# Moving TensorE filler work in a fused two-block kernel: gate products, projection pieces and three warm-up spots

## What was changed

Five things are changed. The table `FILL` gives layer 0's attention two steps instead of three after units 3 and 4, and three instead of two after units 12 and 13, so 32 steps in all by unit 13 as before. One `warm(1)` ahead of the first scores of layer 0 and one between the two transposes of the second mix half are gone (the helper is renamed and loops over the tiles). In layers 2 and 3 the last two steps of gate tile 0 move from the `cum` products behind the `"r"` inversion to the `("Z", 2)` hook within it; the loop that drains `first_gate` behind it then finds nothing left. The eight steps of gate tile 1 within the `"g"` inversion move: one to the point ahead of the first base product, one each to `("Z", 2)` and `("X", 2)`, and one each away from `("Y", 0)`, `("Z", 0)` and `("Y", 1)`.

```diff
--- before.py
+++ after.py
@@ -180,7 +180,7 @@
 RINGS = {"short": (0, 1, 2, 3, 4, 5), "five": (0, 1, 2, 3, 4), "hold": (5,), "long": (6, 7), "unit": (0, 1, 2, 3), "fill": (4, 5)}
 UNITS = ([("sel", h) for h in range(8)] + [("win", h) for h in range(8)] + [("diff0", h) for h in range(4)] + [("diff1", h) for h in range(4)],
          [("moba", h) for h in range(16)])
-FILL = ({**{i: 3 if i in (3, 4, 10, 11) else 2 for i in range(14)}, 14: 4, 15: 4, 16: 4, 17: 4, 21: 3, 22: 3, 23: 2, 24: 2, 25: 2},
+FILL = ({**{i: 2 if i < 10 else 3 for i in range(14)}, 14: 4, 15: 4, 16: 4, 17: 4, 21: 3, 22: 3, 23: 2, 24: 2, 25: 2},
         {**{i: 5 for i in range(6)}, 6: 2, 7: 4, 8: 4, 9: 4, 10: 4, 12: 3, 13: 2, 14: 3, 15: 2, 16: 2, 17: 2})
 PIECE_AT = ({3: 0, 7: 1, 11: 2, 13: 3, 15: 4, 17: 5}, {1: 0, 3: 1, 4: 2, 6: 3, 8: 4, 10: 5})
 HALF_AT = (20, 12)
@@ -590,10 +590,11 @@
                             used(("out", L, n))
                         yield
 
-            def mix_part(L, half, t, ring):
-
-                transposes(("mixT", L, t, half), [view(R, MIX(L) + t * D + (4 * half + i) * P, (1, P)) for i in range(4)], "v",
-                           [at("mix_half_ready", L, half, t)], ring)
+            def mix_half(L, half, ring):
+
+                for t in range(T):
+                    transposes(("mixT", L, t, half), [view(R, MIX(L) + t * D + (4 * half + i) * P, (1, P)) for i in range(4)], "v",
+                               [at("mix_half_ready", L, half, t)], ring)
 
             def attention(L, scores, values, dense, extra):
 
@@ -616,8 +617,7 @@
                     if L == 1 and i == HALF_AT[L]:
                         pe.wait_ge(*at("bank_read_by_scalar", "OT", 1))
                     if L == 0 and i == HALF_AT[L]:
-                        for t in range(T):
-                            mix_part(L, 0, t, "unit")
+                        mix_half(L, 0, "unit")
                     if L == 0 and i == HALF_AT[L] + 1:
                         pe.wait_ge(*at("bank_read_by_scalar", "mixT", L, T - 1, 0))
                     fill(i)
@@ -662,10 +662,7 @@
                     pass
                 if L == 0:
                     warm(4)
-                    for t in range(T):
-                        mix_part(L, 1, t, "short")
-                        if t == 0:
-                            warm(1)
+                    mix_half(L, 1, "short")
                     pe.wait_ge(*at("bank_read_by_scalar", "mixT", L, T - 1, 1))
                 else:
                     pe.wait_ge(*at("bank_read_by_scalar", "OT", 3))
@@ -1046,7 +1042,7 @@
                         for t in range(T):
                             transposes(("cT", L, t), [view(R, LOW + t * 376 + 24, (1, P)), view(R, LOW + t * 376 + 152, (1, 64)),
                                                       view(R, LOW + t * 376 + 216, (1, P))], "a", [at("latents_ready", L)])
-                    elif (what, n) not in (("Y", 2), ("Z", 2)):
+                    elif (what, n) != ("Y", 2):
                         for _ in range(2):
                             next(first_gate, None)
                 first_gate = late_gate(L, 0, "long")
@@ -1064,6 +1060,8 @@
                     if n == 0:
                         for _ in filler:
                             pass
+                        for _ in first_gate:
+                            pass
                         decay_group(0)
                     else:
                         b = open_(("cum", L))
@@ -1072,7 +1070,6 @@
                                 mm(view(ps, b + t * 24 + d * 6, (1, 6)), cc(C_TRI + d * P, P), view(sm, GG + t * 12 + d * 6, (1, 6)),
                                    start=True, stop=True)
                             ins = mm(view(ps, b + t * 24 + 12, (1, 12)), cc(C_ONE, P), view(sm, GG + t * 12, (1, 12)), start=True, stop=True)
-                            next(first_gate, None)
                             if t == 0:
                                 decay_group(2)
                         close(ins, ("cum", L))
@@ -1189,7 +1186,7 @@
                 SCORES = {("base", 11): 0, ("base", 13): 1, ("Y", 0): 2, ("Z", 1): 3, ("X", 2): 4, ("U", 0): 5}
                 PROBS = {("Y", 1): (0, 1), ("VT", 2): (2,), ("U", 0): (3,), ("GS", 0): (4,), ("PU", 0): (5,)}
                 VALUES = {("Z", 2): (0,), ("X", 2): (1,), ("GS", 0): (2,), ("mixR", 0): (3,), ("KS", 1): (4, 5)}
-                GATES = {("base", 14): 2, ("Y", 0): 1, ("Z", 0): 2, ("Y", 1): 2, ("VT", 2): 1}
+                GATES = {("base", -1): 1, ("base", 14): 2, ("Z", 0): 1, ("Y", 1): 1, ("VT", 2): 1, ("Z", 2): 1, ("X", 2): 1}
 
                 def mla_between(what, n):
                     if what == "base" and n >= 0:
```

## The program it belongs to

```python
def reference(x, ...):
    x = first_block(x, ...)      # layer 0: NSA (compressed, selected, window) + differential attention, then MLP
                                 # layer 1: MoBA attention over 16 heads, then MLP
    return second_block(x, ...)  # layers 2 and 3, below

def second_block(x, ...):
    for layer in range(2):
        h = rms_norm_2(x, norm_g[layer])
        cols = split_columns(h @ w_in[layer])
        y_gdn  = gdn_branch(cols, ...)     # chunked gated delta rule, 6 heads, two directions
        y_mla  = mla_branch(cols, ...)     # latent attention, 6 heads
        y_rwkv = rwkv7_branch(cols, ...)   # recurrent branch, 4 heads, two directions
        mix = concat([y_gdn, y_mla, y_rwkv]) * silu(cols['gate'])
        x = x + mix @ w_out[layer]
    return rms_norm_2(x, final_norm_g)
```

## Where the time went without the edit

| what | value |
|---|---|
| median of 3 runs | 1256.61 us (1256.36 to 1257.1) |
| the profiled execution's own time | 1256.61 us |
| its span | 1254.4 us |
| PE busy | 1206.3 us (96%) |
| DVE busy | 735.6 us (59%) |
| ACT busy | 349.3 us (28%) |
| POOL busy | 50.2 us (4%) |
| PE busy in 860 to 920 us / in 1120 to 1180 us | 54.69 / 54.76 of 60 us |
| granted clock in 898 to 902 / 902 to 906 / 906 to 912 us | 0.72 / 0.85 / 1.00 |
| PE's `warm` products | 52 matmuls of 592 ns |

### Profiler output for the unedited kernel

The page is one execution under the profiler, slowest core; times in us unless marked ns, Lnnn a source line. Parts: engine busy times, 40 slices in busy tenths (PEclk is TensorE's granted clock), DMA queues, the critical chain, the costliest instruction groups (busy, mean ns, idle before and its releaser), DMA issues. The chain is left out here.

```text
span 1254.4 us, 18472 instructions
## 1 busy us (share of the span) xinstructions
PE 1206.3 (96%) x7257; PEld 870.2 (69%) x7257; DVE 735.6 (59%) x1473; ACT 349.3 (28%) x754; POOL 50.2 (4%) x100
## 2 busy tenths in 40 slices
PE   6999899999999999999999999999899999999897
PEld 5887548996445685499954458757668587676683
DVE  3154466767354035577654356986688259876883
ACT  2244421211003034221200033243453222534431
POOL 1110000000000000000000000020210000102100
PEclk9999999999999999999999999999999999999999
DMA  9732105545453333054445354311010532220000
GB/s 297 245 139 80 68 1 202 182 155 191 147 199 135 134 135 135 27 204 173 165 171 194 126 179 138 134 68 69 1 53 1 169 133 98 104 69 1 2 2 33
DMA packets 66156, 149.24 MB, mean 119 GB/s; under 512 B 2145, under 2 KB 8183, under 8 KB 66071
## 3 DMA queue, kind: packets, MB, share of 16 engines
q1 hardware_dynamic: 62720, 141.63, 32.2%
q0 software_dynamic: 1472, 3.56, 1.0%
q10 hardware_dynamic: 1879, 2.88, 0.9%
HBM read 146.95 MB, written 1.07 MB: 118 GB/s over the span
## 5 line engine op out<-in xcount | busy, mean ns | idle before, releaser
L1381 ACT ACTIVATE region<-banks 128x384 f32<-128x384 f32 (+8 forms) x159 | 77.0, 484 | 313.1 <-PE banks L448 106.0
L448 PE MATMUL banks<-hnT,weight_slabs 128*128 128x256 f32 x576 | 126.6, 380 | 3.4 <-DVE hnT L1878 3.4
L448 PEld LDWEIGHTS banks<-hnT,weight_slabs 128*128 128x128 f32 x576 | 108.8, 190 | 20.1 <-DVE hnT L1878 4.1
L500 PE MATMUL banks<-weight_slabs,region 128*128 128x512 f32 x256 | 115.1, 592 | 0.0
L500 PEld LDWEIGHTS banks<-weight_slabs,region 128*128 128x128 f32 x256 | 48.5, 190 | 60.3 <-issue 60.3
L500 PE MATMUL banks<-region 128*128 128x512 f32 x192 | 87.6, 592 | 0.0
L1861 DVE TENSOR_TENSOR region<-weight_slabs 128x1024 f32<-128x1024 f32 x32 | 39.2, 1225 | 80.3 <-PE banks L500 76.4
L2026 DVE TENSOR_TENSOR region<-banks,region 128x128 f32<-128x128 f32 x40 | 11.7, 293 | 117.3 <-PE banks L614 91.5
L1861 DVE TENSOR_TENSOR region<-weight_slabs,region 128x1024 f32<-128x1024 f32 x64 | 78.2, 1222 | 1.1
L1861 DVE TENSOR_TENSOR region<-region 128x256 f32<-128x256 f32 (+15 forms) x162 | 75.0, 463 | 5.5 <-DVE region L2333 0.4
L500 PEld LDWEIGHTS banks<-region 128*128 128x128 f32 x192 | 36.5, 190 | 45.9 <-issue 45.9
(11 more groups left out here) (368 smaller groups left out, 1999.1 us busy)
## 6 DMA issues: line engine op xcount, KB each, us to landing
weight_slabs<-in_mlp_w SPq DMA_DIRECT2D x32, 2048.0 KB, 8.6
weight_slabs<-in_w_in SPq DMA_DIRECT2D x10, 2048.0 KB, 7.8
weight_slabs<-in_od_w_in SPq DMA_DIRECT2D x6, 2048.0 KB, 8.1
weight_slabs<-in_ev_w_in SPq DMA_DIRECT2D x4, 2048.0 KB, 11.2
weight_slabs<-in_w_out SPq DMA_DIRECT2D x4, 2048.0 KB, 9.1
weight_slabs<-in_ev_w_out SPq DMA_DIRECT2D x2, 2048.0 KB, 8.2
weight_slabs<-in_od_w_out SPq DMA_DIRECT2D x2, 2048.0 KB, 8.0
weight_slabs<-in_w_in SPq DMA_DIRECT2D x2, 2016.0 KB, 8.1
```

What stands on the lines that cost most here:

```text
L448: ins = mm(view(ps, b + i * S, (1, S)), view(slabs, o + k * width + c0, (1, P)), view(hnT, k * S, (1, S)), start=k == 0, stop=k == KC - 1)
L500: ins = mm(view(ps, b, (1, 512)), view(R, act + k * st, (1, P)), view(w, wt + k * step_, (1, 512)), start=n == 0 and k == 0, stop=n == 7 a ...
L1381: say(A(dst, view(ps, b, *(dims or ((1, n),)), np_=np_), ACT.Copy, scale=scale), read("scalar", *key))
```

## On the chip

Run time went up by 0.59%.

The changed kernel takes 1264.27 us (median of 7 executions, 1258.39 to 1265.84) against 1256.36 us (1255.6 to 1257.1) for the kernel before: 0.59% more, ratio 1.0059 with a 95% interval of 1.0041 to 1.0079. The forecast was 1255.9 us and no measurable change. The profiled execution took 1273.85 us, with a span of 1271.4 us. That is the longest of 32 profiled executions of the changed kernel, so its trace shows the loss larger than it usually is. Their times run from 1257.99 to 1273.85 us.

A forecast was written before the change was run, and what follows sets the result against it. TensorE, busy for 96% of the span, was taken to set the time. The terms 0 - 1.4 - 0.6 + 1.3 = -0.7 us gave 1255.9 us, no measurable change, with a range from 1252.8 to 1258.8 us.

The forecast's parts named there:

- The sum: Whole kernel: 0 for warm products and FILL, -1.4, -0.6 and +1.3 us for the gate steps, together -0.7 us.
- The two dropped warm products cost nothing, as both stood in waits: Before layer 0's first scores and between the second mix transposes: products of about 1 us each, dropping both gives about 0.
- strongest way to the slower side: Clock falls where the warm products stood, about 1.7 us each, plus late gate tile: about 1261 us; slower had chance 0.14.
- Two gate steps moved out of the cum products bring everything forward by 1.9 us, and cost 1.0 us within the 'r' inversion: Layers 2 and 3, "r" inversion and behind: expected gain 0.7 us per layer, 1.4 us for both.
- The moves in the 'g' inversion cost 0.6 to 0.7 us per layer: Layers 2 and 3: two later steps, 1.9 us, hit a full TensorE less a 0.3 us wait; 1.3 us lost for both.
- The filled wait keeps the clock up, for up to 0.6 us: Layer 2's "g" inversion: a step in the 1.63 us wait ahead of the base products may gain up to 0.6 us.
- The FILL table, which spreads the filler steps over layer 0's attention, is a swap of equal steps: Layer 0's attention: equal steps swapped inside a stretch that TensorE sets, effect 0.

## Looking back

### Why the prediction was wrong

**The main cause.** The change made the kernel 7.9 us slower (1264.27 against 1256.36 us), and about two thirds of that, by an estimate, is TensorE's clock. It took products away that kept TensorE busy while it had to wait. The waits that opened (1.54 us ahead of the first scores, 0.72 us within the cum products, 0.42 and 1.32 us in the "g" inversion) are short. In the one traced execution of the changed kernel, its slowest, the granted clock was down to half for 3 to 17 us in or behind four of them, and the two long stretches cost 12.4 of the 17.0 us by which it was longer.

Over 32 executions of the changed kernel time and mean granted clock go together with a correlation of -0.96, and a straight line through them falls by 0.95 us for each 0.001 of clock; 28 executions of the kernel before give 0.98 us. The median clock went from 0.996 to 0.9905, so the clock stands for 5.5 x 0.95 = 5.2 us. On that line the changed kernel at the old clock of 0.996 takes 1259.0 us, which leaves 2.6 us for the new order of the work. The rows show 2.0 us of that order at full clock: 0.55 us per layer for the steps of gate tile 0, which moved from the cum products into the "r" inversion, and 0.45 us per layer for those of gate tile 1, which moved within the "g" inversion. The split is an estimate from a correlation; what backs its first part is that five dummy products per layer in the emptied places brought the median clock back from 0.9905 to 0.996. They did not bring the time back (1263.10 us), since by the rows they held TensorE up by 3.3 us.

Where the clock falls in the other executions is not known. With the steps of gate tile 0 moved alone, and with those of both gate tiles moved, the traced executions have no fall behind an opened wait, so that the opened waits bring the clock down is shown where the whole change was made and for the second lost warm product, and argued for the rest.

**The step that failed.** The sum had no term for clock lost in the waits that it emptied, and it took the two steps of gate tile 0 to give time back (-1.4 us), where even at full clock they cost 1.1 us.

**"The two dropped warm products cost nothing, as both stood in waits": right for the place, wrong for the time.** Alone they cost 2.8 us (1258.73 against 1255.89 us), at a median clock of 0.9935 instead of 0.996. At a mean clock of 0.997 the kernel took 1255.6 us without them and 1255.5 us with them, so all of it lies in the clock. The reading of the trace was correct: TensorE waited for ACT and for DVE with or without them. The step that failed was to price a filler in a wait at zero. The prediction had this fall of the clock as its strongest way to the slower side and put it at 1.7 us per place, in two places only. The price was right where the clock did fall, 1.69 us behind the first in the changed kernel and 1.69 us behind the second in the kernel without the two; but in the changed kernel's traced execution it fell at five other places.

**"Two gate steps moved out of the cum products bring everything forward by 1.9 us, and cost 1.0 us within the 'r' inversion": wrong in both terms.** (The two terms leave 0.9 us of gain per layer; 0.7 was booked, without a reason.) Alone this move cost 2.5 us (1258.42 against 1255.89 us). At full clock the stretch from the Y products of level 2 to the G products of layer 2 grew from 31.11 us (857.73 to 888.84 us) to 31.66 us (859.07 to 890.73 us) in the changed kernel, so 0.55 us per layer. Ahead of the Ur products the two steps filled the short waits for DVE, as forecast, but delayed the last products that ACT must read, and TensorE then waited 0.80 us for ACT: the cost was 1.4 us and not 1.0. Behind them, the decay products need a bank that ACT has yet to read, and waited 0.72 us for it, so 0.9 us came forward and not 1.9. DVE's wait of 6.81 us for TensorE did show that TensorE set the pace there, but not that every step in the stretch was in the way: one of them covered a wait for ACT that the trace could not show as long as it was covered. The other 1.4 us of the 2.5 are what the line above gives for a median clock of 0.9945. That this clock was lost behind the two new waits is not shown: in the traced execution it fell at 33 us, ahead of all that had moved, and at 1166 us, behind a wait of 2.18 us for DVE that the kernel before has too.

**"The moves in the 'g' inversion cost 0.6 to 0.7 us per layer": right in direction, with a smaller size in the rows.** From the first base product to the U products it took 44.55 us instead of 44.10 us in layer 3, 0.45 us more. The step ahead of the base products went into the wait of 1.6 us (0.56 us was left), DVE released the Y products of level 2 as before, and the last two steps stood in TensorE's way. Alone this move took 1256.35 against 1255.89 us, ratio 0.9996 (0.9987 to 1.0006), no change, at a median clock of 0.998 instead of 0.996. At an equal clock of 0.997 it was over 1 us slower, more than the 0.9 us of the rows; the better clock hides it.

**"The filled wait keeps the clock up, for up to 0.6 us": right alone, wrong in the whole.** Where the wait ahead of the base products was about 1.6 us, a fall came in it or within 1 us behind it in two of eight cases (four traced kernels, two layers each); where it was filled to 0.56 or 0.57 us, in none of eight. In the kernel before, such a fall cost 0.45 us: 44.55 us from the first base product to the U products in layer 2, 44.10 us in layer 3 without it. With gate tile 1 moved alone the median clock rose to 0.998, the best of all kernels here. With gate tile 0 moved as well the clock was 0.993 and the two cost 5.1 us, while 0.5 and 2.5 us alone add up to 3.0 us. The intervals overlap (2.3 to 7.0 us for both, 0.5 to 4.4 us for gate tile 0 alone), so whether they cost more together is not settled, nor why they would. The waits are the same ones as alone; what is different is what TensorE did in the 50 us ahead of the base products, and when.

**"The FILL table, which spreads the filler steps over layer 0's attention, is a swap of equal steps": right as far as the median tells.** With it the loss of the dropped warm products stayed at 2.8 us. A fall of the clock in layer 0's attention, at 142 to 153 us, stands in the trace of that kernel and not in the kernel before, so a part in some executions is open.

**The sum.** The forecast was 0 - 1.4 - 0.6 + 1.3 = -0.7 us. The parts measured 2.8 us for the warm products with FILL and 5.1 us for both gate tiles, together 7.9 us, which is the 7.9 us of the whole change; that they agree to the tenth is luck, as each has an interval of about 2 us either way. The range of 1252.8 to 1258.8 us left room for the order of the work and hardly any for the clock, and the three executions of the kernel before that were known agreed within 0.8 us; 28 further ones ran from 1253.68 to 1261.25 us, so even that kernel's spread was wider than it looked.

The Trainium skill, "TensorE: Matmul & The Clock Gate", in its section "The HAM clock gate", says that the number of slow matmuls at a kernel's start varies from one run of a kernel to the next. The runs here agree for the kernel as a whole, as the changed kernel took 1257.99 us at a mean clock of 0.995 and 1273.85 us at 0.981. Its section "A second HAM failure mode: psum-queue depth-cycling" says that frequent micro-idles between groups of matmuls can make the clock go up and down. The trace of the changed kernel fits that too: the waits in or behind which it fell were 0.7 to 2.2 us each.

### What to carry to other kernels

In a kernel whose matmul engine is nearly always busy, a filler product in a wait can be worth more than its place: before taking one away, look at the waits left near it, and expect a price in the clock, which shows in the spread and the median and not in every execution. A product that looks as if it stood in the way can be covering a wait for another engine's read of a bank; follow that bank before counting the product's full time as gain. Changes to such a kernel are judged by several executions with the mean clock beside each time, never by one, and compared at equal clock where there are enough of them: a single trace tells where the clock fell in that execution and not where it falls.

### What was not expected of the hardware

The clock fell behind a wait of only 0.72 us: the same twelve products took 1.58 us in layer 2 and 2.73 us in layer 3 of one execution of the changed kernel, behind the same wait. And the same waits of 0.4 and 1.3 us in the "g" inversion left the clock at full speed in one kernel (mean 0.999) and in another the clock fell in the 1.3 us wait and stayed down for about 17 us, so the length of a single wait does not tell whether the clock falls. The commonest place was one that no edit opened: six falls, in five of the eight traces, stand behind the wait of 2.17 or 2.18 us for DVE in the "g" inversion, which other traces pass at full clock. And in the kernel with the steps of gate tile 0 moved, which differs from the kernel before from about 860 us on, the clock fell to half at 33 us, and that cost some 3 of the 5.1 us by which its traced span is longer.
